# A recurrent tile in another order: scalings and rotary part swapped, the bonus moved among the levels, weight-chunk transfers moved behind the transposes' copies, level 5 ahead of the tanh

## The edit

Four parts. On VectorE the scalings (`f_scale`) come before the rotary part (`f_rot`). The three operations of the bonus leave `f_scale` for a function of their own, which runs for tile t after level 2 of tile t and writes to another scratch buffer. On ScalarE `renew`, which stores the last weight chunk of the tile before and fetches two new ones, comes after `turn`. Also on ScalarE, level 5's copies come before the two tanh of `f_z`.

```diff
--- before.py
+++ after.py
@@ -1266,8 +1266,8 @@
                 f_exp(0, 0)
 
             def body(t, u, i):
+                turn(t)
                 renew(t, u)
-                turn(t)
                 if later(t, 1):
                     square_a(t - 1)
                 level(t, 1)
@@ -1283,8 +1283,8 @@
                 f_loraT(t + 1)
                 chunk(t, u, i, 2)
                 chunk(t, u, i, 3)
+                level(t, 5)
                 f_z(t + 1, 1 - u)
-                level(t, 5)
                 f_gate(t + 1, 1 - u)
                 level6(t)
                 f_exp(t + 1, 1 - u)
@@ -1364,12 +1364,14 @@
                 tt(e1[:], e1[:], sh[u][:, 0:WA], ALU.mult).then_inc(scaled_d.sem, 1)
                 dve.wait_ge(exp_a.sem, exp_a.at(t, 3))
                 stt(e2[:], kk[:], -1.0, e2[:], ALU.mult, ALU.mult).then_inc(scaled_d.sem, 1)
+
+            def f_bonus(t, u):
                 dve.wait_ge(rot_d.sem, rot_d.at(t))
-                tt(t1[:], sh[u][:, 0:WA], kp[:], ALU.mult).then_inc(bonus_d.sem, 1)
+                tt(t3[:], sh[u][:, 0:WA], kp[:], ALU.mult).then_inc(bonus_d.sem, 1)
                 dve.wait_ge(bonus_d.sem, bonus_d.at(t, 1))
-                tt(t1[:], t1[:], v("r_k"), ALU.mult).then_inc(bonus_d.sem, 1)
+                tt(t3[:], t3[:], v("r_k"), ALU.mult).then_inc(bonus_d.sem, 1)
                 dve.wait_ge(bonus_d.sem, bonus_d.at(t, 2))
-                nc.vector.tensor_reduce(bonus[u][:], heads(t1[:], HA), AX, ALU.add).then_inc(bonus_d.sem, 1)
+                nc.vector.tensor_reduce(bonus[u][:], heads(t3[:], HA), AX, ALU.add).then_inc(bonus_d.sem, 1)
 
             def f_rot(t, u, k):
                 dve.wait_ge(ret_in[u].sem, (k + 1) * 32)
@@ -1379,6 +1381,8 @@
                 sin = fc[u][:, FC_SIN:FC_SIN + 32].unsqueeze(1).broadcast_to([P, 16, 32])
                 a4, b4 = (z[:].rearrange("p (h two d) -> p h two d", two=2, d=32) for z in (t3, t1))
                 r4 = rot[:].rearrange("p (h two d) -> p h two d", two=2, d=32)
+                if later(t, 1):
+                    dve.wait_ge(bonus_d.sem, bonus_d.at(t - 1))
                 tt(t3[:].rearrange("p (n d) -> p n d", d=32), x, cos, ALU.mult).then_inc(rot_d.sem, 1)
                 tt(t1[:].rearrange("p (n d) -> p n d", d=32), x, sin, ALU.mult).then_inc(rot_d.sem, 1)
                 dve.wait_ge(rot_d.sem, rot_d.at(t, 2))
@@ -1466,7 +1470,7 @@
             def moments_a(t, u, sample):
                 moments(ya_d, t, 0, HA, NA, (y_p, B[4]), yA)
                 dve.wait_ge(sil_g.sem, sil_g.at(t))
-                dve.wait_ge(bonus_d.sem, bonus_d.at(t if sample else t + 1))
+                dve.wait_ge(bonus_d.sem, bonus_d.at(t))
                 tt(heads(t1[:], HA), heads(sh[u][:, 2 * WA:3 * WA], HA), over(bonus[u][:], NA), ALU.mult).then_inc(ya_d.sem, 1)
 
             def tail(t, u, c):
@@ -1532,6 +1536,7 @@
             def ret_spread():
 
                 dve.wait_ge(exp_a.sem, exp_a.at(NT))
+                dve.wait_ge(bonus_d.sem, bonus_d.at(NT))
                 for half in range(2):
                     for h in range(HB):
                         src = curB[0][0:TS, 512 + h * NV:512 + (h + 1) * NV].unsqueeze(1).broadcast_to([TS, 4, NV])
@@ -1600,8 +1605,8 @@
                 f_z(0)
                 f_lwa(0)
                 f_kk2(0, 0)
+                f_scale(0, 0)
                 f_rot(0, 0, 0)
-                f_scale(0, 0)
 
             def body(t, u, i):
                 lowers(t, mc)
@@ -1613,6 +1618,7 @@
                 if later(t, 1):
                     norms1(t - 1)
                 level(t, 2, mc)
+                f_bonus(t, u)
                 chunk(t, u, 0)
                 f_mix(t + 1, 1 - u, i + u)
                 chunk(t, u, 1)
@@ -1632,11 +1638,12 @@
                 f_lwa(t + 1)
                 f_kk2(t + 1, 1 - u)
                 level6(t)
+                f_scale(t + 1, 1 - u)
                 f_rot(t + 1, 1 - u, i + u)
-                f_scale(t + 1, 1 - u)
                 tail(t, u, mc)
 
             def end():
+                f_bonus(NT, 0)
                 ret_spread()
                 lowers(NT, mcs)
                 grams(NT, 0, mcs)
```

## What the kernel has to compute

```python
sh = sc + (proj[:, :-1, :SHIFT_WIDTH] - sc) * mu_shift          # token shift
log_w = -softplus(-(decay_base + tanh(w_lo) @ w_decay_up)) - 0.5
decay = exp(-exp(log_w))
a = sigmoid(aaa_base + a_lo @ w_aaa_up)
kk = normalized per head (k * k_k);  k = k * (1 + (a - 1) * k_a)
def step(S, inp):                                               # 8 heads of 64, over all tokens
    sa = einsum('bhvk,bhk->bhv', S, -kk_t)
    S = S * w_t + sa (kk_t * a_t)^T + v_t k_t^T
    return S, einsum('bhvk,bhk->bhv', S, r_t)
y_a = head_norm(y_a) + sum(r4 * k4 * r_k, -1) * v4              # the second term is the "bonus"
y_a = y_a * g
q_b, k_b = rotary(q_b, pos), rotary(k_b, pos) * 64 ** -0.5      # retention, 4 heads, chunks of 128
o_b, ret1 = retention_chunked(q_b, k_b, v_b, ret0, 128)
y = concat([y_a, head_norm(o_b) * silu(g_b)])
```

## The kernel as it stood

| | before |
|---|---|
| median of 3 runs | 1589.73 us |
| profiled execution, its own time | 1575.79 us |
| its span | 1574.1 us |
| TensorE busy | 1306.7 us (83%) |
| VectorE busy | 920.8 us (58%) |
| ScalarE busy | 468.6 us (30%) |
| GpSimd busy | 395.7 us (25%) |
| mean granted TensorE clock | 0.906 |

### Profiler output for the unedited kernel

One profiled execution on the slowest core, in us unless ns is written; L12 is line 12 of the kernel. 1 busy time (PEld: TensorE's weight loads), 2 busy tenths in 40 slices (PEclk: granted clock), 3 DMA queues, 4 the chain that ended last, 5 costly groups with the idle time before them and its releaser, 6 DMA issues. The chain is left out here.

```text
span 1574.1 us, 31690 instructions
## 1 busy us (share of the span) xinstructions
PE 1306.7 (83%) x12154; PEld 822.3 (52%) x12155; DVE 920.8 (58%) x1534; ACT 468.6 (30%) x801; POOL 395.7 (25%) x455
## 2 busy tenths in 40 slices
PE   6999999947788786877878949981699999976987
PEld 3555566626666675666667525440355555533443
DVE  5466545447787786786876854443143333436785
ACT  3233334323333333333422122220132322322232
POOL 0022222203435245254352101114100000012331
PEclk9999999969888988898997669995799999998999
DMA  9899999989533434425220433318889887333431
GB/s 388 308 368 373 374 332 321 332 300 384 184 113 137 167 109 166 167 77 188 93 79 15 152 134 121 112 68 349 337 329 345 339 347 289 120 131 123 143 128 54
DMA packets 108940, 338.17 MB, mean 215 GB/s; under 512 B 9745, under 2 KB 43153, under 8 KB 106393
## 3 DMA queue, kind: packets, MB, share of 16 engines
q1 hardware_dynamic: 63000, 168.42, 28.6%
q0 software_dynamic: 31136, 114.57, 20.3%
q10 hardware_dynamic: 14688, 53.48, 9.5%
HBM read 203.53 MB, written 132.94 MB: 214 GB/s over the span
## 5 line engine op out<-in xcount | busy, mean ns | idle before, releaser
L317 PE MATMUL pj_ps<-pj_wh,pj_xh 128*128 128x448 f16 (+1 forms) x576 | 196.2, 341 | 14.3 <-DVE pj_wl L200 14.3
L317 PE MATMUL pj_ps<-pj_wl,pj_xh 128*128 128x448 f16 (+1 forms) x576 | 196.1, 341 | 0.0
L317 PE MATMUL pj_ps<-pj_wh,pj_xl 128*128 128x448 f16 (+1 forms) x576 | 196.1, 340 | 0.0
L2291 PE MATMUL ex_ps<-ex_w,ex_xh 128*128 x512 | 153.5, 382 | 3.3 <-issue 1.7
L200 DVE SCALAR_TENSOR_TENSOR pj_xT<-pj_xT 128x1024 f16<-128x1024 f32 x61 | 74.7, 1225 | 77.6 <-ACT pj_xT L195 77.4
L1678 POOL TENSOR_TENSOR mx_ET<-mx_L,arena 128x256 f32<-128x256 f32 x80 | 83.7, 1067 | 120.7 <-ACT mx_L L1148 110.3
L195 ACT ACTIVATE pj_xT<-pj_xT 128x1024 f16<-128x1024 f32 x61 | 64.3, 1054 | 136.0 <-DMA pj_xT<-in_wx 113.3
L2291 PE MATMUL ex_ps<-ex_w,ex_xl 128*128 x256 | 97.5, 381 | 0.0
L2397 DVE SCALAR_TENSOR_TENSOR ex_th<-ex_th,ex_ps 128x256 f32<-128x256 f32 x32 | 13.5, 421 | 131.3 <-ACT ex_th L2355 131.3
L897 PE MATMUL mx_ps<-mx_X,mx_MT 64*64 64x64 f32 x1312 | 67.5, 250 | 25.2 <-ACT mx_X L1158 22.7
L2597 PE MATMUL fi_gate<-h_rows,fi_hh 128*128 128x512 f16 x288 | 87.1, 385 | 1.4 <-DVE fi_hl L200 1.4
(11 more groups left out here) (447 smaller groups left out, 2901.6 us busy)
## 6 DMA issues: line engine op xcount, KB each, us to landing
ex_w<-ws SPq DMA_DIRECT2D x16, 2048.0 KB, 10.0
pj_xT<-in_wx POOLq DMA_DIRECT2D x61, 512.0 KB, 6.2
ws<-pj_xT POOLq DMA_DIRECT2D x61, 512.0 KB, 6.8
mx_s0T<-in_wx ACTq DMA_DIRECT2D x35, 512.0 KB, 5.1
ws<-mx_r ACTq DMA_DIRECT2D x35, 512.0 KB, 3.4
sorted_h<-mx_zero SPq DMA_DIRECT2D x32, 512.0 KB, 8.7
arena<-ws SPq DMA_DIRECT2D x16, 1024.0 KB, 13.7
ex_x<-sorted_h POOLq DMA_DIRECT2D x32, 512.0 KB, 8.2
```

Source lines behind the costliest of these rows:

```text
L317: mm = nc.tensor.matmul(bank[b][:, 0:width], x[:, m, k], packed(y, u, mixed)[:, k], start=(k == 0 and n == 0), stop=(k == KD - 1 and n == 2))
L2291: m = mm(B[u][:], a[u][:, k], w, start=(k == 0 and n == 0), stop=(k == KD - 1 and n == 2))
```

## Measured

The edit saved 2.8% of the run time.

The changed kernel takes 1543.11 us (median of 4, 1540.7 to 1543.43) against 1589.24 us for the kernel before (median of 4, 1578.24 to 1590.25): ratio 0.9722, 95% interval 0.9678 to 0.9766. In 25 further executions, made beside the first four experiments, the kernel before took 1572.66 to 1589.38 us, median 1580.79; against that median the gain is 37.7 us.

A forecast was written before the change was run, and what follows sets the result against it. The prediction took the chain that hands one 128-token tile to the next, over ScalarE at a boundary, as the bound. 18 + 8 - 6 = 20 us less gave 1570 us, 8 times in 10 between 1557 and 1582.

The forecast's parts named there:

- Boundary, forecast 18 us: Between tiles, the first transposes' copy waits behind ScalarE's transfers; moving them saves 18 us over seven boundaries.
- Level 5, forecast 8 us: TensorE's next matmul waits 1.61 us for copies behind two tanh; reordering gains 1 us a tile, 8 us.
- Bonus, charged 6 us: Moved ahead of the token-shift sum, it and GpSimd's masks slow each other: 0.8 us a tile, 6 us lost.
- Scalings, forecast as little: Before the rotary part they move little, since the transposes needing them wait for TensorE's chunk part anyway.
- The way to the other side: Bonus delays masks and level 3 by 2.1 us, later fetches the splits by 3 us a tile: 1605 us; slower 0.07.

The follow-up runs named there:

- the first four experiments: The kernel before with one part each: transfers moved, 1554.67 us; level 5's copies first, 1576.12 us; bonus moved, 1578.52 us; scalings first, 1581.02 us.

## Afterwards

### Why the forecast had the direction right and less than half the size

In what follows a boundary is the time from the last copy of a tile's levels to the first copy of the next tile's transposes, both on ScalarE; the levels are the time from that first copy to the last.

**The main cause.** The kernel became faster because ScalarE no longer issues three weight transfers, and waits for VectorE's half of the chunk that one of them stores, ahead of the copies that take a tile's first transposes out of PSUM. With the transfers moved alone the kernel took 1554.67 us against 1580.79, 26.1 us less; with the transfers put back alone in the changed kernel it took 1560.83 us against 1543.11, 17.7 us more.

**Where the sum failed.** The prediction added 18 us for the transfers and 8 us for level 5 and took off 6 us for the bonus: 20 us, where 46.1 were measured. Two steps failed. The transfers were priced by TensorE's wait alone, with nothing for the granted clock after the wait: moved alone they gave 26.1 us. And the bonus was charged 6 us that no run shows. Of the missing 26 us, about 8 belong to the transfers, 6 to the bonus and 8 to the starting figure; the 4 that are left go to level 5 together with the scalings, and are not clear of noise.

**Boundary, forecast 18 us: the mechanism held, the worth was too small.** The prediction read a wait of about 3.5 us per tile and took 18 us for seven boundaries. In the traces the boundaries are 17.4 us shorter with all four parts and 18.4 us with the transfers alone, so the size was right there. It came from five boundaries, 16.5 of the 17.4 us; in the two where the loop over tile pairs returns, TensorE starts about 3.5 us late by itself, and most of the issuing fell into that time.

**The granted clock, not in the sum.** Windows of 5 us around the boundary from tile 1 to tile 2 (columns: busy us of TensorE, its weight loads, VectorE, ScalarE, GpSimd, then the granted clock), before and then after:

```profile
465.00:470.00 5.00, 0.70 (x8) 0.46 (x6) 4.55 (x8) 1.44 (x3) 0.00 (x0) 0.86 0.32 106
470.00:475.00 5.00, 5.00 (x77) 4.33 (x78) 0.78 (x2) 2.29 (x6) 2.23 (x4) 0.50 1.02 342
```

```profile
455.00:460.00 5.00, 4.77 (x103) 4.28 (x98) 4.71 (x12) 2.83 (x7) 0.00 (x0) 1.00 0.27 108
460.00:465.00 5.00, 4.68 (x94) 3.66 (x94) 3.32 (x8) 3.12 (x7) 2.98 (x5) 1.00 0.21 37
```

Before, TensorE is busy for 0.70 of 5 us, and in the next 5 us the granted clock is 0.50, the 1.2 GHz level, while it is busy throughout. After, it is busy nearly all along and the clock stays at 1.00, the 2.4 GHz level. The Trainium skill, "TensorE: Matmul & The Clock Gate", Part 1, says that the throttle is the default and that activity releases it; the four windows agree. The same four transposes behind the gap take 1.12 us before and 0.66 us after:

```profile
470.00 1.12 PE L792 MATMUL mx_ps<-mx_ident,mx_e 128*128 128x128 f32 x4 [4.30 <-ACT mx_arT L1144]
```

```profile
460.01 0.66 PE L792 MATMUL mx_ps<-mx_ident,mx_e 128*128 128x128 f32 x4 [0.24 <-ACT mx_arT L1144]
```

What this is worth can be read where only the transfers were moved. From the first copy of tile 0 to that of the sample tile, before and with the transfers moved:

```profile
350.08:834.48 484.40, 383.92 (x7018) 320.64 (x7017) 379.29 (x703) 175.59 (x361) 204.60 (x187) 0.89 0.44 156
```

```profile
349.71:810.68 460.97, 377.09 (x7018) 313.66 (x7017) 383.12 (x702) 175.21 (x361) 209.10 (x187) 0.92 0.47 164
```

Of the 23.4 us, 18.4 lie in the boundaries and 5.1 in the levels, though the transfers now stand in the levels; 4.6 of these 5.1 lie between a tile's first copy and level 1's, that is right behind the gap. This is one execution of each kernel. Over the whole of these two executions the difference is 18.7 us, because the part behind the tiles, which the edit leaves alone, took 745 us against 740. The mean clock of whole executions was 0.908 to 0.917 with the transfers moved and 0.895 to 0.910 in the 25 of the kernel before.

**Level 5, forecast 8 us: right mechanism, size open.** The prediction took a wait of 1.61 us for copies that stand behind two tanh, and let VectorE's weight split limit the gain to 1 us a tile. With level 5's copies moved alone TensorE's waits for the levels' copies fell from 22.7 to 9.4 us, but the time only by 4.7 us: the boundaries grew by 3.8 us, since a tile that ends sooner waited for the same held queue. On top of the moved transfers it may give more: transfers, level 5 and scalings together took 1542.57 us, 12.1 us less than the transfers alone, or 9.5 us by the ratios to the kernel before, 0.9748 and 0.9808. Their intervals overlap, so that the two gains help each other is likely and not shown.

**Bonus, charged 6 us: this step failed.** The prediction said that the bonus, put where TensorE waits for GpSimd's masks, would delay masks and level 3. Moved alone it gave 1578.52 us against 1580.79, ratio 0.9943 to 1.0005, which leaves no room for 6 us more; and the changed kernel takes 1543.11 us, against 1542.57 with the bonus put back in the tail. What it delays is the token-shift sum. Level 3 gains 4.5 us in eight tiles because its masks are made before the sum starts, level 4 loses 4.4 us because its masks now meet the sum. The Trainium skill, "SBUF — State Buffer", section "SBUF: two separate sides", describes the SBUF port pair of VectorE and GpSimd as an exclusive lock; the trace agrees in kind, four masks taking 5.5 us beside a sum that takes 2.6, where two masks take 1.41 us elsewhere.

**Scalings, forecast as little: right.** Alone they gave 1581.02 us against 1580.79.

**The starting figure.** The forecast was taken from 1589.73 us, near the upper end of what the kernel before shows (1572.66 to 1589.38 us in 25 executions, longer on the whole where the mean clock is lower). Against the median of those 25, 1580.79 us, the gain is 37.7 us and not 46.1; that the measured gain looks so large is for these 8 us the luck of the starting figure.

**The way to the other side** had two parts: the bonus pushing masks and level 3 back, which did not happen, and later fetches holding up the splits by 3 us a tile, 24 us. The second is real but smaller: with the four parts the splits wait 17.5 us for their chunks, against 5.3 before. With the transfers moved alone they wait 12.4 us, and the stretch of the levels that holds the first two splits took 52.3 us against 52.5, so there the waits fell into slack.

### What to carry to other kernels

An engine's queue that both computes and issues transfers holds up its next copy by every wait that stands ahead of a transfer, here by 3.56 us; put transfers behind the work that another engine waits for, and check that there is a gap where they land. When TensorE idles for some microseconds at each step, look at the granted clock just after the gap as well: here moving the transfers took 18.4 us of gaps away and gave 26.1 us. Before charging for work that is put ahead of a wait, ask what it delays in turn; here it only swapped which masks met the long sum.

### What the runs showed of the hardware that was not expected

Where the loop over tile pairs returns, TensorE's first matmul started 3.48 us late after the change and 3.55 us before it, with no engine to wait for. In that time its sequencer was in the loop's branch: 3.92 and 3.94 us at the two returns after the change, 3.99 us at both before it, and 0.083 us where the loop was left, while the same branch took ScalarE, VectorE and GpSimd 0.04 to 0.07 us. Why it is so long on TensorE alone was not tried. The kernel before varied by 1.1% between executions (1572.66 to 1589.38 us) with the mean granted clock going from 0.910 to 0.896 at the two ends.
